# Seven RMS norms of a two-layer trunk: sums on quarter columns, a small root, gates and scales taken ahead

## What was changed

The sums of a norm are laid out differently. `sum_squares` now makes four products for each tile: each takes 32 columns of ones and a quarter of the tokens (66, `TQ`), and writes 32 partitions, so that quarter j of the tokens has its sums on partitions 32j to 32j+31. ACT takes a Sqrt of 128x66 in place of Ln and Exp of 128x264, DVE a reciprocal of it (`roots`), and four products (`spread`) with one column of the identity broadcast to 128x128 bring the roots of all 264 tokens to all partitions, in PSUM. The bank differs by norm (`ROOT_BANK`).

The rest of a norm goes by tile. In `post`, DVE multiplies each tile of `y` with its gate before the roots are there (each after its square), then, with the roots, multiplies a tile by them out of PSUM and adds the tile before it into `xT`, 16 instructions in turn. For k = 3 and 7 the squares move from DVE to ACT, tile by tile behind the last `add_back`. In `pre`, DVE multiplies `xT` with the scale ahead of the roots, then each tile with the roots; ACT adds the shift tile by tile. Squares of k = 2, 4, 6 go to free memory in place of `hT`. PE begins the router (its loops turned, tiles outside) and the first product of a projection tile by tile (`h_act`, `h_ready`). At the end the six groups of transposes have a PSUM bank each, and DVE copies one of the six. `cb_add` begins at 8 in place of 1 (`BACK0`), and some semaphores are merged. The diff, cut to its core:

```diff
+        ACT_NORMS, DVE_NORMS = (2, 3, 4, 6, 7), (0, 1, 5)
+        ROOT_BANK = (7, 7, 6, 1, 6, 7, 6, 1)
+        TQ = T // 4
+        roots = rstd[:, 0:TQ]
+            return {1: tiles_at(12 * T), 2: tiles_at(0), 4: tiles_at(0), 6: tiles_at(16 * T)}.get(k, hT)
+        def spread_roots(k):
+            return psum[:, ROOT_BANK[k], 128:128 + T]
...
-                    last = mm(psum[:, 7, 0:T], ones, squares(k)[:, c, :], c == 0, c == DT - 1)
+                    for j in range(4):
+                        last = mm(psum[32 * j:32 * j + 32, ROOT_BANK[k], 0:TQ], ones[:, 0:32], squares(k)[:, c, j * TQ:(j + 1) * TQ], c == 0, c == DT - 1)
                 last.then_inc(S["ss_mm"], 1)
+            def spread(k):
+                pe.wait_ge(S["root_set"], k + 1)
+                for j in range(4):
+                    last = mm(spread_roots(k)[:, j * TQ:(j + 1) * TQ], ident[:, 32 * j:32 * j + 1].broadcast_to([P, P]), roots)
+                last.then_inc(S["root_mm"], 1)
+            def norm(k):
+                sum_squares(k)
+                spread(k)
...
-            mod_units(2, MOD_AT[0])
-            pe.wait_ge(S["sd_ready"], 1)
-            pe.wait_ge(S["h_ready"], 1)
+            mod_units(2, 6)
+            spread(0)
+            mod_units(6, MOD_AT[0])
...
                 for c in range(DT):
+                    if pos == 0:
+                        pe.wait_ge(S["h_ready"], c + 1)
...
-                pe.wait_ge(S["h_ready"], 2 * l + 2)
-                pe.wait_ge(S["h_act"], 2 * l + 1)
-                for t in range(3):
-                    for c in range(DT):
+                for c in range(DT):
+                    pe.wait_ge(S["h_act"], DT * 2 * l + c + 1)
+                    for t in range(3):
...
-                if n >= 2:
-                    pe.wait_ge(S["fin_sb"], n - 1)
                 for c in range(4):
-                    last = tr(psum[0:TR, n % 2, c * P:(c + 1) * P], xT[:, half * 4 + c, t * TR:(t + 1) * TR])
+                    last = tr(psum[0:TR, 2 + n, c * P:(c + 1) * P], xT[:, half * 4 + c, t * TR:(t + 1) * TR])
...
             def root(k):
                 act.wait_ge(S["ss_mm"], k + 1)
-                inverse_root(rstd[:, :], psum[:, 7, 0:T], eps[:, 0:1]).then_inc(S["sd_ready"], 1)
+                f(roots, psum[:, ROOT_BANK[k], 0:TQ], ACT.Sqrt, bias=eps[:, 0:1]).then_inc(S["sd_ready"], 1)
...
-                act.wait_ge(S["norm_half"], k // 2)
-                for c in range(4):
-                    last = f(hT[:, c, 0:NPR], hT[:, c, 0:NPR], ACT.Identity, bias=sh[:, c, 0:1], scale=sc[:, c, 0:1])
-                last.then_inc(S["h_act"], 1)
+                for c in range(DT):
+                    act.wait_ge(S["normed"], DT * (k // 2 - 1) + c + 1)
+                    f(hT[:, c, 0:NPR], hT[:, c, 0:NPR], ACT.Identity, bias=sh[:, c, 0:1]).then_inc(S["h_act"], 1)
...
+                for c in range(DT):
+                    act.wait_ge(S["cb_add"], end * CB_R + (c + 1))
+                    f(squares(4 * l + 3)[:, c, :], yacc[:, c, :], ACT.Square, scale=D ** -0.5).then_inc(S["sq_act"], 1)
+                root(4 * l + 3)
...
             def inverse_root(k):
-                dve.wait_ge(S["ss_mm"], k + 1)
                 dve.wait_ge(S["sd_ready"], k + 1)
+                V.reciprocal(roots, roots).then_inc(S["root_set"], 1)
+                dve.wait_ge(S["root_mm"], k + 1)
...
+            def pre(k, l, half):
+                sh, sc = mod[:, l, 3 * half], mod[:, l, 3 * half + 1]
+                for c in range(DT):
+                    dve.wait_ge(S["y_done"], DT * (k // 2 - 1) + c + 1)
+                    V.tensor_scalar(hT[:, c, prompt], xT[:, c, prompt], sc[:, c, 0:1], None, ALU.mult)
+                v(V.tensor_tensor(hT[:, :, samples], xT[:, :, samples], sc[:, :, 1:NSEQ], ALU.mult))
+                inverse_root(k)
+                v(V.tensor_tensor(hT[:, :, samples], hT[:, :, samples], wide(k, samples), ALU.mult))
+                v(V.tensor_tensor(hT[:, :, samples], hT[:, :, samples], sh[:, :, 1:NSEQ], ALU.add))
+                for c in range(DT):
+                    V.tensor_tensor(hT[:, c, prompt], hT[:, c, prompt], spread_roots(k)[:, prompt], ALU.mult).then_inc(S["normed"], 1)
+            def post(k, l, half, y, tile_ready=None):
+                g = mod[:, l, 3 * half + 2]
+                def gate(c):
+                    name, norms = ("sq_ready", DVE_NORMS) if tile_ready else ("sq_act", ACT_NORMS)
+                    dve.wait_ge(S[name], DT * norms.index(k) + c + 1)
+                    V.tensor_scalar(y[:, c, prompt], y[:, c, prompt], g[:, c, 0:1], None, ALU.mult)
                 for c in range(DT):
                     if tile_ready:
                         dve.wait_ge(S[tile_ready[0]], tile_ready[1] + c + 1)
+                        V.scalar_tensor_tensor(squares(k)[:, c, :], y[:, c, :], 1.0 / D, y[:, c, :], ALU.mult, ALU.mult).then_inc(S["sq_ready"], 1)
+                    if c:
+                        gate(c - 1)
+                gate(DT - 1)
+                v(V.tensor_tensor(y[:, :, samples], y[:, :, samples], g[:, :, 1:NSEQ], ALU.mult))
                 inverse_root(k)
+                def add(c, at):
+                    dve.wait_ge(S["vec"], at)
+                    V.tensor_tensor(xT[:, c, :], xT[:, c, :], y[:, c, :], ALU.add).then_inc(S["y_done"], 1)
                 for c in range(DT):
+                    done[0] += 1
+                    V.tensor_tensor(y[:, c, :], y[:, c, :], spread_roots(k), ALU.mult).then_inc(S["vec"], 1)
+                    if c:
+                        add(c - 1, done[0] - 1)
+                add(DT - 1, done[0])
...
+            dve.wait_ge(S["fin_tr"], 5)
+            V.tensor_copy(final_rows(4), final_part(4)).then_inc(S["fin_sb"], 1)
```

More of the change, by code:

```diff
@@ L47 @@
 ESLOTS = 12
-ONE = 1
+ONE, BACK0 = 1, 8
 CAP = 64
@@ L529, in load @@
                 pool.dma_start(dst, src).then_inc(S[s], 16)
-            for name in ("ht_sb", "gsil", "ghid", "os_a", "os_b", "cb_add", "unit_used", "wt_set"):
+            for name in ("ht_sb", "gsil", "ghid", "os_a", "os_b", "unit_used", "wt_set"):
                 pool.sem_inc(S[name], ONE)
+            pool.sem_inc(S["cb_add"], BACK0)
             with nc.allow_non_contiguous_dma(reason="small vectors"):
@@ L1156, in _ @@
             pe.wait_ge(S["out_sb"], 12)
-            sum_squares(5)
-            sum_squares(6)
+            norm(5)
+            norm(6)
             moe(1)
-            sum_squares(7)
+            norm(7)
             for n in range(6):
@@ L1334, in _ @@
             moe(0)
-            root(3)
             pre(4)
@@ L1355, in _ @@
             moe(1)
-            root(7)
             for n in range(6):
-                act.wait_ge(S["fin_tr"], n + 1)
-                half, t = n // 3, n % 3
-                out = xo[0:TR, t, :].rearrange("p (d c) -> p c d", c=DT)[:, half * 4:half * 4 + 4, :]
-                f(out, psum[0:TR, n % 2, :].rearrange("p (c d) -> p c d", c=4), ACT.Copy).then_inc(S["fin_sb"], 1)
+                if n != 4:
+                    act.wait_ge(S["fin_tr"], n + 1)
+                    f(final_rows(n), final_part(n), ACT.Copy).then_inc(S["fin_sb"], 1)
         @block.vector
@@ L1378, in inverse_root, with wide, shift_samples @@
             def inverse_root(k):
-                dve.wait_ge(S["ss_mm"], k + 1)
                 dve.wait_ge(S["sd_ready"], k + 1)
-            def rms(k, src, tile_ready=None):
+                V.reciprocal(roots, roots).then_inc(S["root_set"], 1)
+                dve.wait_ge(S["root_mm"], k + 1)
+            def wide(k, cols, n=DT):
+                return spread_roots(k)[:, cols].unsqueeze(1).broadcast_to([P, n, cols.stop - cols.start])
+            def shift_samples(l, half):
+                sh, sc = mod[:, l, 3 * half], mod[:, l, 3 * half + 1]
+                v(V.tensor_tensor(hT[:, :, NPR:T], hT[:, :, NPR:T], sc[:, :, 1:NSEQ], ALU.mult))
+                v(V.tensor_tensor(hT[:, :, NPR:T], hT[:, :, NPR:T], sh[:, :, 1:NSEQ], ALU.add))
+            prompt, samples = slice(0, NPR), slice(NPR, T)
+            def pre(k, l, half):
+                sh, sc = mod[:, l, 3 * half], mod[:, l, 3 * half + 1]
+                for c in range(DT):
[13 more added lines that the diff above has]
+                    V.tensor_scalar(y[:, c, prompt], y[:, c, prompt], g[:, c, 0:1], None, ALU.mult)
                 for c in range(DT):
@@ L1399, in shift_prompt @@
-            def shift_prompt(l, half, tiles):
-                sh, sc = mod[:, l, 3 * half], mod[:, l, 3 * half + 1]
-                for c in tiles:
-                    last = V.tensor_scalar(hT[:, c, 0:NPR], hT[:, c, 0:NPR], sc[:, c, 0:1], sh[:, c, 0:1], ALU.mult, ALU.add)
-                last.then_inc(S["h_ready"], 1)
-            def pre(k, l, half):
-                inverse_root(k)
-                V.tensor_tensor(hT[:, 0:4, :], xT[:, 0:4, :], wide(4), ALU.mult).then_inc(S["norm_half"], 1)
-                v(V.tensor_tensor(hT[:, 4:8, :], xT[:, 4:8, :], wide(4), ALU.mult))
```

(14 more changed lines are left out.)

77 lines of the change are left out of this document (34 added, 43 removed).

## What the kernel has to compute

```python
h = rmsnorm(x, ng[0]) * (1.0 + sc1) + sh1
y = mixer(h)
x = x + g1 * rmsnorm(y, ng[1])
h = rmsnorm(x, ng[2]) * (1.0 + sc2) + sh2
f = moe(h)
x = x + g2 * rmsnorm(f, ng[3])
```

## The kernel as it stood

| | |
|---|---|
| Time, median of 3 runs | 1621.25 us (1618.42 to 1622.4) |
| The profiled execution | 1618.74 us, its span 1616.7 us |
| PE busy | 1506.2 us (93% of the span) |
| DVE busy | 611.1 us (38%) |
| ACT busy | 307.3 us (19%) |
| POOL busy | 116.6 us (7%) |
| Mean granted clock of TensorE | 0.966 of full speed |
| DMA | 523 MB, mean 324 GB/s |

### Profiler output for the unedited kernel

One profiled execution on the slowest core, in us unless ns is written; L12 is line 12 of the kernel. 1 busy time (PEld: TensorE's weight loads), 2 busy tenths in 40 slices (PEclk: granted clock), 3 DMA queues, 4 the chain that ended last, 5 costly groups with the idle time before them and its releaser, 6 DMA issues.

```text
span 1616.7 us, 29097 instructions
## 1 busy us (share of the span) xinstructions
PE 1506.2 (93%) x10971; PEld 1015.8 (63%) x10971; DVE 611.1 (38%) x1552; ACT 307.3 (19%) x609; POOL 116.6 (7%) x123
## 2 busy tenths in 40 slices
PE   5999888789999999999998799699999999999993
PEld 2767567676666666666655688576666666666662
DVE  2037554253333333333434232524333334334343
ACT  1012002331111111111112321421111111111112
POOL 0000160010000000000000000000000000000000
PEclk9999898989999999999999899799999999999997
DMA  9897883438999999999993631369999999999941
GB/s 389 341 367 280 297 277 109 193 100 340 398 420 420 416 408 416 411 415 410 410 409 155 270 130 50 114 225 404 414 416 421 416 412 420 409 417 418 405 198 27
DMA packets 81444, 523.21 MB, mean 324 GB/s; under 512 B 14298, under 2 KB 14426, under 8 KB 21104
## 3 DMA queue, kind: packets, MB, share of 16 engines
q1 hardware_dynamic: 68400, 495.12, 75.9%
q0 software_dynamic: 12992, 27.35, 5.1%
HBM read 537.18 MB, written 4.74 MB: 335 GB/s over the span
## 4 chain that ended last, share of the span: by engine, by line
PE 92%; DVE 3%; ACT 2%; issue 1%; DMA 1%; SPq 0%; POOL 0%; ACTq 0%; DVEq 0%
PE psum L644 85%; PE psum L647 7%; DMA ring<-in_w_mod 1%; ACT L1175 1%; ACT arena L1175 1%; DVE arena L1417 1%; DVE hT L1402 0%; ACT rstd L1175 0%; DVE hT L1408 0%; DVE hT L1409 0%; DVE xT L1422 0%; ACT ring L1175 0%; DVE arena L1647 0%; DVE ring L1437 0%; DVE arena L1771 0%
## 5 line engine op out<-in xcount | busy, mean ns | idle before, releaser
L644 PE MATMUL psum<-ring,arena 128*64 128x256 f32 (+2 forms) x5552 | 705.4, 410 | 2.7 <-ACT arena L1175 2.3
L644 PEld LDWEIGHTS psum<-ring,arena 128*64 128x64 f32 (+1 forms) x5552 | 369.4, 138 | 295.1 <-issue 159.2
L1175 ACT ACTIVATE arena<-psum 128x512 f32<-128x512 f32 (+4 forms) x468 | 216.1, 497 | 1036.7 <-PE psum L644 537.9
L644 PE MATMUL psum<-arena 128*128 128x264 f32 (+2 forms) x2096 | 295.5, 311 | 12.2 <-issue 9.6
L644 PEld LDWEIGHTS psum<-arena 128*128 128x128 f32 (+1 forms) x2096 | 229.8, 166 | 80.4 <-issue 43.2
L644 PE MATMUL psum<-hT,ring 128*128 128x264 f32 x928 | 218.9, 395 | 13.2 <-DVE hT L1402 11.4
L1744 DVE TENSOR_TENSOR arena<-arena,psum 128x264 f32<-128x264 f32 x528 | 222.5, 429 | 10.4 <-PE psum L644 2.5
L644 PEld LDWEIGHTS psum<-hT,ring 128*128 128x128 f32 x928 | 179.5, 195 | 54.3 <-issue 17.7
L1771 DVE COPY arena<-psum 128x512 f32<-128x512 f32 x64 | 44.3, 692 | 274.1 <-PE psum L644 274.1
L604 POOL DMA_INDIRECT arena<-h_rows,slot_idx x68 | 67.5, 993 | 971.2 <-DVE slot_idx L1733 915.8
L647 PEld LDWEIGHTS psum<-K,arena 128*128 128x128 f32 (+3 forms) x937 | 102.9, 139 | 40.7 <-issue 32.2
(11 more groups left out here) (189 smaller groups left out, 463.5 us busy)
## 6 DMA issues: line engine op xcount, KB each, us to landing
ring<-in_moe_w_gate SPq DMA_DIRECT2D x128, 1024.0 KB, 10.5
ring<-in_moe_w_up SPq DMA_DIRECT2D x128, 1024.0 KB, 11.7
ring<-in_moe_w_down SPq DMA_DIRECT2D x128, 1024.0 KB, 8.8
ring<-in_w_mod SPq DMA_DIRECT2D x48, 1024.0 KB, 8.2
ring<-in_ab_w_in SPq DMA_DIRECT2D x13, 1024.0 KB, 7.5
ring<-in_gm_w_in SPq DMA_DIRECT2D x8, 1024.0 KB, 6.3
ring<-in_ab_w_out SPq DMA_DIRECT2D x4, 1024.0 KB, 7.2
ring<-in_gm_w_out SPq DMA_DIRECT2D x4, 1024.0 KB, 4.8
```

What stands on the lines that cost most here:

```text
L644: return nc.tensor.matmul(out, lhsT, rhs, start=start, stop=stop)
L1175: return nc.scalar.activation(out, in_, func, **kw)
```

## Timing with the edit

Run time went down by 1.7%.

The changed kernel takes 1593.32 us (median of 4 runs, 1589.96 to 1599.06) beside 1621.83 us of the kernel before on the same chip: ratio 0.9831, 95% interval 0.9816 to 0.9847. The forecast was 1597.5 us with a range of 1586 to 1610. The profiled execution took 1594.19 us with a span of 1592.1 us, 24.6 us less than the span before. The medians are 28.5 us apart; executions of one kernel differ by several us, so the two differences need not agree.

The account below looks back on a forecast made before the run. PE was taken to bound the kernel, its waits lying in the norms; savings of 4.7 + 6.0 + 5.4 + 4.1 + 2.2 = 22.4 us took the profiled 1618.74 to 1596.3, the predicted median being 1597.5 us, range 1586 to 1610.

Parts of the forecast that it names:

- A saving in a norm passes to the end: Whole kernel: PE is busy outside the norms, so time saved in a norm shortens the run one for one.
- Rival 4: PE comes early to a wait for data and gives the gain back; half lost, about 1609 us; chance 0.06.
- First and third pair: Norm pairs before the routers: routers end earlier by 4.7 us in the first pair, 6.0 us in the third.
- no table load on the chain: Sign of being right: no table load and no Exp on the chain of waits in norms 1 to 7.
- Late next is VectorE itself: First pair: after the tiles at 316.1 us, VectorE's scales and samples run to 319.1, then the reciprocal to 319.6.
- Second pair: Norms before the second mixer: gMLP begins at 898.95 instead of 904.35 us, 5.4 us saved.
- Last norm: Norm before the final transposes: last copy ends at 1599.6 instead of 1603.73 us, 4.1 us saved.
- First norm: Before the first projection: PE waits for one of eight `shift_prompt`, not all, 2.2 us saved.
- Sums, root and spread here cost nothing: First norm: they are covered by PE's wait for conditioning weights; without that cover they would cost 3 us.
- (1): Rival: many small VectorE operations cost more, 0.43 us each, cold spreads 2.7; about 1608.5 us; chance 0.14.
- (2): Rival: PE's clock stays up or rises sooner, at the routers and first positions; 11 us more, about 1586; chance 0.13.
- (3): Rival: quarter sums are slower, 1.2 instead of 0.3 us a tile; 1633 us; chance 0.05.

Follow-up runs that it names:

- act_scale: The changed kernel with the prompt's scale in norms 2, 4 and 6 taken by ScalarE's shift instead of VectorE; 1590.8 us, ratio 0.9811 to the kernel before.
- gate_mult: The changed kernel with gates of norms 3 and 7 inside the multiplication by the root, Sqrt's table loaded before the squares; 1590.5 us, ratio 0.9830.
- norm0_fill: The changed kernel with 22 products of ones by ones, results unread, behind norm 0's sums; 1594.8 us, ratio 0.9829 to the kernel before.
- warm: The changed kernel with products whose results nobody reads put into PE's waits in norms 1 to 7; 1585.7 us, ratio 0.9770 to the kernel before.
- all_tiles: The changed kernel with PE waiting for all eight tiles at both routers and the second mixer's first position; 1600.7 us, ratio 0.9879 to the kernel before.
- full_warm: light with full-width sums, Ln and Exp, no spread, and 12 to 18 fillers behind each norm's sums in norms 1 to 7; 1589.7 us, ratio 0.9815.
- light_warm: light with fillers in PE's waits: one a tile, 4 before each spread, 6 to 10 after it; 1578.9 us, ratio 0.9733 to the kernel before.
- light: The changed kernel with act_scale and gate_mult together, Sqrt's table also ahead of the last copy in norms 1 and 5; 1583.5 us, ratio 0.9770.

## Review

### Why the prediction was right, point by point

**A saving in a norm passes to the end.** Right: experts' stages and the second mixer (96.46 us in both traces) kept their lengths, but for the gate product that had run cold before. Rival 4 came only in the first norm, below.

**First and third pair: 4.7 and 6.0 forecast, 5.7 and 6.9 measured.** The mechanism was right, several terms were a little large, and the third pair's own figures, 30.4 less 24.5, give 5.9. Sums: 0.17 us a tile instead of 0.3, though only part counted, since Sqrt stood 0.4 us longer behind its table load. A sign of being right, no table load on the chain, thus failed here. Spread: 1.11 warm (1.25) and 1.98 cold (1.85). Tiles: 0.34 an operation, as forecast. Scales with the samples: 2.3 us instead of 3.0, as a scale alone starts every 0.27 us. "Late next is VectorE itself" was right, and act_scale prices it at 0.9 us. The router was 7.30 us at half clock.

**Second pair: 5.4 forecast, 4.9 measured.** The mis-sized term is the spread of norm 3, taken as 1.25 "warm as in the first pair"; the clock had fallen between 876 and 878 us and it took 1.98, 0.7 to 0.8 us more. Gates with samples, 2.3 us instead of 2.95, gave most of that back, and the mixer's first output came 0.2 us later after its first product than before, where one-by-one tiles were to cost nothing. The exposed table load was hidden by the gates, as forecast, and with both gone gate_mult gained 2.6.

**Last norm: 4.1 forecast, 4.4 measured.** Again a cold spread, 1.98, but faster gates (2.3 us), and transposes of 4.73 us in all where 5.75 were forecast.

**First norm: 2.2 forecast, nothing measured.** This step failed: it held the last conditioning product fixed, with "Sums, root and spread here cost nothing". In the kernel before, that product waited for its weights, began at 28.14 us and ended at 29.20; in the changed one it ended at 31.32, although its weights had landed at 29.01. It did not wait for them: PE was late itself, since the spread (25.93 to 27.91) stood between these products and, with the clock at 0.50 from 22 to 30 us, products took up to 1.94 instead of 1.07 us. The saving by tile was lost to that. norm0_fill, with the spread at full clock, gave no time back, since there the last product waited for its weights. They landed between 28.27 and 29.51 us in the twelve profiles with this norm 0, at 28.09 in the one profile of the kernel before, although the changed kernel issued the load sooner (15.88 us, before 21.11). The DMA engines were full in both, 423 and 422 GB/s from 16 to 32 us; why none landed as early as before stays open.

**The total.** In part it was luck. The four stages were forecast at 20.2 us and gave 21.9, which made up for most of the 2.2 us that the first norm did not give; of the profiled difference 1.7 us more is the gate product that had run cold before. The medians lie 28.5 us apart, and where the rest of that lies is not shown. Two signs, the gMLP near 899 and the last copy near 1600 us, are told in the old kernel's time without the gains ahead of them; with these they would be 892 and 1581, and 892.64 and 1579.25 were measured.

**Rivals.** (1) fell: operations 0.34 us apart, cold spreads 1.98 and not 2.7. By the rule that the prediction cites from the Trainium skill ("VectorE: DVE Perf Modes", The DRAIN you can't avoid) they would lie a full duration, 0.43 us, apart. The same section adds that a next operation that is not held starts earlier; the rows, 0.34 apart, agree with that. (2) did not come by itself: the clock was 0.50 up to the router; warm shows that its price was sized well, for fillers bring the router to 3.97 us. (3) fell: 0.17 us a tile. The Trainium skill ("TensorEngine Tiling (Array Packing)", Instruction Overhead), with its floor of about 60 cycles, had led to an estimate of 0.2 us; the measured 0.17 lies close to it.

**What the prediction did not separate.** It priced the pair as a whole. Undone alone, the narrow sums, roots and spread cost nothing (85.4 and 85.4), the by-tile gates, scales and hand-over together 4.4, the squares on ScalarE 6.4: 10.8 of the 21.9 us. The hand-over by tile by itself is worth 8.7 (all_tiles), more than the group it stands in: the early gates and scales held up the reciprocal, and did better inside ScalarE's shift (act_scale) and, with the table load ahead, inside the multiplication (gate_mult). The rest belongs to no single part, since each covers for another: of the narrow form's 2.4 us in norm 1 only 1.3 were left at the end of A, behind table load, scales and cold spread, and those in norm 3 lay under the gates, while full_warm shows the same form worth 13.7 us, 1.7 of it the router's clock, once these are out of the way. How the remaining 11 us divide stays open, and neither the narrow sums without the small root nor the transposes in a bank each were undone by themselves.

### What to carry to other kernels

Before narrowing an operation ask what ends beside it: here the 2.4 us that narrow sums save lay in part or wholly under a table load, gates and scales, and paid in full only after these were moved to engines that had the time or into an instruction that ran anyhow. A short serial step between two products also costs what follows it: where PE idles in a norm its clock falls to half, and the router behind it pays 3.3 us; products whose results nobody reads, shorter in sum than the wait, brought that back. With runs that differ by several us in stretches that the change does not touch, compare stages between two fixed events.

### What the hardware showed that was not expected

- 64 records of 66 columns, four abreast, run in 1.34 us, 21 ns each; at half clock eight take 0.45 us instead of 0.32.
- Fillers (128x128 by 128 columns, two records each) have a price for the group: two of them show as 0.71 us at full clock, four as 1.16, eight as 2.05. One more costs 0.22 us, as the 0.233 us of a record of 264 columns suggests for two records of about half the width; the group adds some 0.26.
- Two waits of PE, 0.77 and 1.16 us, with 1.09 us of transposes between them were followed by a gate product at half clock in one run (light_warm, 5.36 us) and at full clock in another with the same waits (light, 3.67 us). Over all profiles with these waits it was 4 of 26 loops; what decides it was not found. With the waits filled both loops ran at full clock, in the one profile taken.
- Sqrt costs one table load of 1.28 us, Ln and Exp one each: ahead of a copy or of squares it was hidden.
